# An f32 kernel of two transformer blocks on one core: three edits, in the delta-rule scan, a blanking store's queue, and the order inside an expert's unit

## The chip, the core and the metric

The kernel runs on one core of a Trainium2 chip. A core has TensorE (PE), VectorE (DVE), ScalarE (ACT), GpSimd (POOL) and SyncE (SP), which work on their own instruction lists and wait for each other by semaphores. Transfers between the device memory and the on-chip memory run on 16 DMA engines; SyncE, ScalarE and GpSimd each issue them on a queue of their own. The metric is the time on the device of one execution, in microseconds (us).

## The reference

Everything is float32. Two stacked parts are computed for 512 tokens of width 1024 (and 256 context tokens for the first mixer): a block with two layers (a bidirectional gated DeltaNet mixer, a short convolution mixer, each followed by a mixture of experts with 32 experts, two for each token) and a block with one layer (two other mixers and 64 experts, eight for each token, beside shared ones). Two pieces matter here.

The gated delta rule, per head and in chunks (the kernel's chunks have 128 tokens):

```
kb  = kc * bc
L   = strictly lower part of (kb kc^T) * decay
sol = solve (I + L) sol = [ vc * bc , kb * exp(gc) ]      # u, w
v_new  = u - w s
s_next = s * exp(gc_last) + k_dec^T v_new
o      = (qc * exp(gc)) s + ((qc kc^T) * decay) v_new
```

This is a chain over the chunks, once forth and once back, through the state s. With X = (I + L)^-1 the new values can be had as X (v beta) - (X (k beta exp g)) s, or as X (v beta - beta exp(g) (k s)): the same sum in another order.

An expert, for the tokens routed to it:

```
y = (silu(x @ w1[e]) * (x @ w3[e])) @ w2[e]
```

## The kernel before

The program is a sequence of stages with a barrier between them. Inside a stage the order of each engine's instructions is written out by hand in one function for each engine, and semaphores tie them together.

**Heads stage** (`delta_heads`, run for two groups of four heads, `hg` 0 and 1). TensorE projects keys, queries and values, ScalarE and VectorE do the convolution, silu and norms. Beside that the inverses of the 16 x 16 diagonal blocks of I + L are found: SyncE sends the gates to device memory and back in another layout (L678, L680), later the compacted key products (L686, L689), and at last the inverses (L692, L695). VectorE meets these at `decay_args` (L868, needs the gates) and `inverse` (L883, needs the keys), in the middle of its list; what stands behind them there waits too. For `hg == 0` ScalarE also issues `blank_rows` (L213), one store of 25 MB of zeros to the buffer `expert_rows` in device memory. SyncE waits for it at the stage's end.

**Scan stage** (`delta_scan`, again for two groups). Six steps, of which the first two are over context chunks (no queries there) and four over latent ones; in each step both directions d = 0 and 1 are done, direction by direction, in `bank(d, 0..3)` of PSUM. TensorE's list for a step: `scores` for both directions; `keys_on_state` (k s); `first_level` and three levels of `level_z` and `level_pq`, which build the inverse X; `values` (X times bV); `queries_on_state`; `update` (the state product and the attention product). VectorE forms the lower triangle (L1214), subtracts beta exp(g) (k s) from v beta (L1229, `unseen`), takes part in the levels (L1242, L1245), and at the end copies the new values (L1254), adds to the state (L1258) and to the output (L1263 to L1276) for one direction, then for the other.

**Expert stage** (`sparse_experts_stage`, layers 0, 1 and 2). Tokens are gathered in units of 64 rows, each for one expert. TensorE's list for a unit (`unit`) is: `gate_and_up` for the first half of the hidden columns, then for the second; `turn_a(u, 0)`, the transpose of the first half of the activation, which needs ScalarE's silu (L2049) and VectorE's product (L2095); `turn_x(u + 1, 0)`, half of the transposes of the next unit's tokens; `down_product(u, down, 0)`, which needs ScalarE's copy of the transposed activation (L2056); then `turn_a`, `turn_x` and `down_product` of the second half. ScalarE's list for a unit is silu, copy, silu, copy, the copy of the next tokens, and the issue of two stores of the result (L2072), once VectorE has copied it (L2099). The weights, 6 MB for an expert in layers 0 and 1 and 3 MB in layer 2, come in through SyncE's queue into two sets of buffers.

## Time and profile before

| | us |
|---|---|
| runs, median (lowest to highest) | 4315.12 (4303.99 to 4316.8) |
| profiled execution, own time | 4315.12 |
| its span | 4313.3 |
| TensorE busy | 3396.9 (79%) |
| VectorE busy | 1324.5 (31%) |
| ScalarE busy | 787.0 (18%) |
| GpSimd busy | 734.6 (17%) |
| heads stage, first and second | 161.6 and 148.9 |
| scan stage, first and second | 200.9 and 199.6 |

The span is what the profiler's first and last instruction enclose. A busy share is a mean over stages with very different limits. The page also cuts the span into forty slices of 107.8 us; those of the expert stages of layers 0 and 1 show DMA at 9 tenths and some 410 GB/s, those of the last expert stage TensorE at 9 tenths. The TensorE clock stands beside them: it is granted at one of two levels, and the mean over this execution is 0.876 of the full one.

### The profile page before, as it was taken

Reading aid. Unit: us, or ns where it says so; the run is one execution under the profiler, and the core shown is the slowest. Engines: PE = TensorE matmul, PEld = TensorE weight load, DVE = VectorE, ACT = ScalarE, POOL = GpSimd, SP = SyncE. Lnnn points to the kernel's source line nnn. Section 1 sums busy time; section 2 is a strip of 40 time slices with the busy share of each in tenths; the row PEclk is TensorE's granted clock in tenths of the full one; section 3 lists DMA queues with packets and bytes.
Section 4 is the critical chain, followed back from the end, with each engine's and each line's share of the span. In section 5 each row is a group of like instructions: output and inputs, shape, how many; then the busy total and the mean of one; then the engine's idle time right before and its main releaser. Section 6 shows DMA issues by size and latency. Waiting matters only on the chain. (4 is left out here: it accounts for less than half of the span.)

```text
span 4313.3 us, 61137 instructions
## 1 busy us (share of the span) xinstructions
PE 3396.9 (79%) x22290; PEld 2078.7 (48%) x22291; DVE 1324.5 (31%) x2469; ACT 787.0 (18%) x1815; POOL 734.6 (17%) x795
## 2 busy tenths in 40 slices
PE   4978898886788875994898865986758779999990
PEld 2458758833444442333454432441435446666660
DVE  2465474523100113114010013017445251111116
ACT  1332242210111111000111111110015112222220
POOL 0004204300211110000211110005200023333333
PEclk7989999987899997996999987988668889999995
DMA  7770010024699995324799984330020229998975
GB/s 260 206 162 1 2 47 24 4 96 183 238 418 410 408 377 204 140 97 166 308 397 418 418 355 182 122 117 0 0 71 1 95 107 370 384 364 315 367 294 190
DMA packets 170521, 897.00 MB, mean 208 GB/s; under 512 B 76376, under 2 KB 79002, under 8 KB 124315
## 3 DMA queue, kind: packets, MB, share of 16 engines
q1 hardware_dynamic: 110572, 740.62, 43.2%
q10 hardware_dynamic: 38196, 104.40, 7.9%
q0 software_dynamic: 21632, 50.37, 3.6%
q8 instruction: 76, 1.25, 0.1%
q14 instruction: 45, 0.37, 0.0%
HBM read 834.79 MB, written 82.54 MB: 213 GB/s over the span
## 5 line engine op out<-in xcount | busy, mean ns | idle before, releaser
L1949 PE MATMUL ps<-weight_ring,moe_xT 128*64 128x128 f32 (+1 forms) x2656 | 447.0, 329 | 63.2 <-DMA weight_ring<-in_w_dram 62.3
L1949 PE MATMUL ps<-moe_spare,moe_xT 128*64 128x128 f32 (+1 forms) x2528 | 423.0, 327 | 62.6 <-issue 62.6
L1951 PE MATMUL ps<-weight_ring,moe_xT 128*64 128x128 f32 (+1 forms) x2656 | 447.5, 329 | 0.0
L1951 PE MATMUL ps<-moe_spare,moe_xT 128*64 128x128 f32 (+1 forms) x2592 | 442.5, 331 | 0.0
L2095 DVE TENSOR_TENSOR moe_act<-moe_sg,ps 64x128 f32<-64x128 f32 (+1 forms) x344 | 118.8, 345 | 1024.1 <-ACT moe_sg L2049 1024.1
L1949 PEld LDWEIGHTS ps<-weight_ring,moe_xT 128*64 128x64 f32 x2656 | 332.7, 142 | 207.3 <-DMA weight_ring<-in_w_dram 78.0
L1949 PEld LDWEIGHTS ps<-moe_spare,moe_xT 128*64 128x64 f32 x2528 | 315.1, 141 | 175.7 <-issue 121.0
L1918 POOL COPY moe_xg<-moe_xin 64x1024 f32<-64x1024 f32 x172 | 177.7, 1033 | 1158.7 <-PE ps L1932 868.3
L1951 PEld LDWEIGHTS ps<-weight_ring,moe_xT 128*64 128x64 f32 x2656 | 331.9, 142 | 0.0
L1951 PEld LDWEIGHTS ps<-moe_spare,moe_xT 128*64 128x64 f32 x2592 | 324.5, 142 | 0.0
L2099 DVE COPY moe_y<-ps 128x512 f32<-128x512 f32 x172 | 119.0, 692 | 495.9 <-PE ps L1960 495.7
L1960 PE MATMUL ps<-weight_ring,moe_aT 128*64 128x512 f32 x928 | 237.5, 612 | 26.9 <-ACT moe_aT L2056 13.6
L2049 ACT ACTIVATE moe_sg<-ps 64x128 f32<-64x128 f32 (+1 forms) x344 | 108.1, 314 | 747.7 <-PE ps L1951 716.0
L1960 PE MATMUL ps<-moe_spare,moe_aT 128*64 128x512 f32 x888 | 225.4, 608 | 19.9 <-ACT moe_aT L2056 11.7
L1903 POOL DMA_INDIRECT moe_xin<-hidden,moe_icol x184 | 177.4, 964 | 145.3 <-POOL moe_icol L1899 144.5
L2056 ACT ACTIVATE moe_aT<-ps 128x64 f32<-128x64 f32 (+1 forms) x344 | 84.8, 247 | 574.7 <-PE ps L1942 574.3
L1932 PE MATMUL ps<-base,moe_xg 64*128 64x64 f32 x1336 | 138.0, 225 | 49.7 <-POOL moe_xg L1918 49.7
L2261 PE MATMUL ps<-hT,weight_ring 128*128 128x512 f32 x384 | 171.1, 606 | 5.6 <-DMA weight_ring<-in_w_in_b_dram 3.8
L717 PE MATMUL ps<-delta_hx,weight_ring 128*128 128x512 f32 x384 | 171.7, 600 | 3.5 <-PEq L191 3.5
L2377 PE MATMUL ps<-hT,weight_ring 128*128 128x512 f32 x320 | 141.3, 599 | 2.2 <-PEq L191 1.9
L1942 PEld LDWEIGHTS ps<-base,moe_act 64*128 64x128 f32 x462 | 52.7, 136 | 177.0 <-issue 177.0
L1932 PEld LDWEIGHTS ps<-base,moe_xg 64*128 64x128 f32 x1336 | 109.4, 140 | 50.3 <-issue 50.2
(631 smaller groups left out, 5055.8 us busy)
## 6 DMA issues: line engine op xcount, KB each, us to landing
weight_ring<-in_w_dram SPq DMA_DIRECT2D x96, 2048.0 KB
moe_spare<-in_w_dram SPq DMA_DIRECT2D x92, 2048.0 KB, 12.5
weight_ring<-in_w_exp_gu_dram SPq DMA_DIRECT2D x32, 2048.0 KB
moe_spare<-in_w_exp_gu_dram SPq DMA_DIRECT2D x32, 2048.0 KB
expert_rows<-moe_y ACTq DMA_DIRECT2D x344, 128.0 KB
moe_spare<-in_w_exp_dn_dram SPq DMA_DIRECT2D x16, 2048.0 KB
weight_ring<-in_w_exp_dn_dram SPq DMA_DIRECT2D x16, 2048.0 KB
expert_rows<-delta_o ACTq DMA_DIRECT2D x1, 25088.0 KB, 132.0
```

The costliest lines, as they stand in the source:

```text
L717: last = nc.tensor.matmul(m.ps[:, b, :], w[:, k, h * P:(h + 1) * P], hx[:, k, CT:CT + T], start=(k == 0), stop=(k == KD - 1))
L1903: nc.gpsimd.indirect_dma_start(out=xin[:, b, :], out_offset=None, in_=hidden, in_offset=bass.IndirectOffsetOnAxis(ap=icol[:, b:b + 1], axi ...
L1918: nc.gpsimd.tensor_copy(xg[:], xin[:, b, :]).then_inc(s.x_moved, 1)
L1932: last = nc.tensor.transpose(m.ps[:, 2, k * UR:(k + 1) * UR], xg[:, k * P:(k + 1) * P], m.ident[0:UR, 0:UR])
L1949: nc.tensor.matmul(m.ps[0:UR, half, 0:W], xT[:, k, :], gate[:, k, cols], start=(k == 0), stop=(k == KD - 1))
L1951: last = nc.tensor.matmul(m.ps[UR:P, half, 0:W], xT[:, k, :], up[:, k, cols], start=(k == 0), stop=(k == KD - 1))
L1960: last = nc.tensor.matmul(m.ps[h * UR:(h + 1) * UR, 5, :], aT[:, j, :], down[:, j, h * 512:(h + 1) * 512], start=(j == 0), stop=(j == FC - 1))
L2049: nc.scalar.activation(sg[UR:P, half * W:half * W + W], m.ps[0:UR, half, 0:W], ACT.Silu).then_inc(silu[half], 1)
L2095: nc.vector.tensor_tensor(act_[:, cols], sg[UR:P, cols], m.ps[UR:P, half, 0:W], ALU.mult).then_inc(acted[half], 1)
L2099: nc.vector.tensor_copy(yo[:, b, :], m.ps[:, 5, :]).then_inc(s.y_copied, 1)
L2261: last = nc.tensor.matmul(m.ps[:, 4 * (c % 2) + j, :], w[:, k, q * P:(q + 1) * P], hT[:, k, :], start=(k == 0), stop=(k == KD - 1))
L2377: last = nc.tensor.matmul(m.ps[:, u % 4, :], w[:, k, c0:c0 + P], hT[:, k, :], start=(k == 0), stop=(k == KD - 1))
```

## The change

1. In the scan `keys_on_state` and VectorE's `unseen` are gone. Instead GpSimd forms bK = k beta exp(g), and TensorE multiplies it by the inverse (`make_w`) behind the last level; ScalarE copies the result negated to Z, and `chain` sums X (v beta) and Z s in PSUM. `chain` does values, queries and update for one direction and then for the other; before, each of the three was done for both directions. The buffer bK takes the place of V. `nbege` becomes `bege`.
2. `blank_rows` is issued by SyncE at the start of its list for the first heads stage, not by ScalarE.
3. In an expert's unit `turn_a(u, 0)` stands in the middle of the second half of `gate_and_up`, and `turn_x(u + 1, 0)` behind the first `down_product`.

```
@@ delta_heads, sync
+            if hg == 0:
+                blank_rows(m, sp, p.o[:, 0, :])
             sp.wait_ge(s.gates_moved, 1)
@@ delta_heads, scalar
-            if hg == 0:
-                blank_rows(m, act, p.o[:, 0, :])
@@ delta_scan, tensor
-            def keys_on_state(i, d):
-                e, b, c = S2[d], B[d], cols(order[d][i])
-                pe.wait_ge(e.zero, 1)
-                pe.wait_ge(e.state, i)
...
+            def make_w(i, d):
+                e, b = S2[d], B[d]
+                pe.wait_ge(e.xt, LV * (i + 1))
+                pe.wait_ge(e.bk, i + 1)
+                pe.wait_ge(e.state, i)
                 for h in range(4):
-                    last = nc.tensor.matmul(hd(bank(d, 3), h), p.kT[:, h, c:c + P], hd(b["S"], h),
+                    last = nc.tensor.matmul(hd(bank(d, 3), h), hd(b["bK"], h), hd(b["XT"], h),
                                             start=True, stop=True)
-                last.then_inc(e.k_s, 1)
...
+                last.then_inc(e.w, 1)
+
+            def chain(i, d):
+                e, b, t = S2[d], B[d], order[d][i]
+                pe.wait_ge(e.wcopied, i + 1)
+                pe.wait_ge(e.bv, i + 1)
+                pe.wait_ge(e.zero, 1)
                 for h in range(4):
-                    last = nc.tensor.matmul(hd(bank(d, 0), h), hd(b["XT"], h), hd(b["bV"], h), start=True, stop=True)
+                    nc.tensor.matmul(hd(bank(d, 0), h), hd(b["XT"], h), hd(b["bV"], h), start=True, stop=False)
+                    last = nc.tensor.matmul(hd(bank(d, 0), h), hd(b["Z"], h), hd(b["S"], h),
+                                            start=False, stop=True)
                 last.then_inc(e.vps, 1)
...
                 for d in range(2):
                     scores(i, d)
-                for d in range(2):
-                    keys_on_state(i, d)
...
                 for d in range(2):
-                    values(i, d)
+                    make_w(i, d)
                 for d in range(2):
-                    queries_on_state(i, d)
-                for d in range(2):
-                    update(i, d)
+                    chain(i, d)
@@ delta_scan, scalar
+                for d in range(2):
+                    e, b = S2[d], B[d]
+                    act.wait_ge(e.w, i + 1)
+                    act.wait_ge(e.pq, LV * (i + 1))
+                    nc.scalar.mul(b["Z"], bank(d, 3), -1.0).then_inc(e.wcopied, 1)
@@ delta_scan, gpsimd
+                    nc.gpsimd.tensor_tensor(h3(b["bK"]), h3(p.k[:, t, :]), column(gate(p.bege, t, d), 4, P),
+                                            ALU.mult).then_inc(e.bk, 1)
@@ delta_scan, vector
-                    dve.wait_ge(e.k_s, i + 1)
-                    dve.wait_ge(e.bv, i + 1)
-                    for h in range(4):
-                        j = 8 * d + 4 * hg + h
-                        last = nc.vector.scalar_tensor_tensor(out=hd(b["bV"], h), in0=hd(bank(d, 3), h),
-                                                              scalar=p.nbege[:, t, j:j + 1], in1=hd(b["bV"], h),
-                                                              op0=ALU.mult, op1=ALU.add)
-                    last.then_inc(e.unseen, 1)
...
-                    nc.vector.tensor_copy(b["V"], bank(d, 0)).then_inc(e.vnew, 1)
+                    nc.vector.tensor_copy(b["bK"], bank(d, 0)).then_inc(e.vnew, 1)
@@ sparse_experts_stage, tensor
                 pe.wait_ge(acted[1], u + 1)
-                gate_and_up(gate, up, 1, 0, KD)
+                gate_and_up(gate, up, 1, 0, KD // 2)
                 turn_a(u, 0)
-                turn_x(u + 1, 0)
+                gate_and_up(gate, up, 1, KD // 2, KD)
                 weights_there(2)
                 pe.wait_ge(s.y_copied, u + 1)
                 down_product(u, down, 0)
+                turn_x(u + 1, 0)
                 turn_a(u, 1)
                 turn_x(u + 1, 1)
```

How it moves instructions, at two places. TensorE's list at the end of the scan's first step, before (`x_resident`, `scan_extra` and `modulation` are memory that the scan lends for its buffers; L1043 is the last of the levels, L1065 `values`, L1084 the state product, L996 and L1003 `scores`, L1056 `keys_on_state`, L1019 `first_level`):

```order
L1043 MATMUL ps<-scan_extra 128x64 x4
L1065 MATMUL ps<-x_resident 128x128 x4
L1065 MATMUL ps<-scan_extra 128x128 x4
L1084 MATMUL ps<-x_resident,modulation 128x128 x4
L1084 MATMUL ps<-scan_extra 128x128 x4
L996 MATMUL ps<-delta_masks,delta_g 128x128 x4
L1003 MATMUL ps<-kT 128x128 x4
L996 MATMUL ps<-delta_masks,delta_g 128x128 x4
L1003 MATMUL ps<-kT 128x128 x4
L1056 MATMUL ps<-modulation,kT 128x128 x4
L1056 MATMUL ps<-scan_extra,kT 128x128 x4
L1019 MATMUL ps<-base,x_resident 128x128 x4
```

The same place of the change (L1056 is now `make_w`, L1066 and L1067 the two value products of a head, which alternate four times for each direction; L1080 is the state product, L995 and L1002 `scores`, L1018 `first_level`):

```order
L1056 MATMUL ps<-x_resident 128x128 x4
L1056 MATMUL ps<-scan_extra 128x128 x4
L1066 MATMUL ps<-x_resident 128x128
L1067 MATMUL ps<-modulation,x_resident 128x128
...
L1080 MATMUL ps<-x_resident,modulation 128x128 x4
L1066 MATMUL ps<-scan_extra 128x128
L1067 MATMUL ps<-scan_extra 128x128
...
L1080 MATMUL ps<-scan_extra 128x128 x4
L995 MATMUL ps<-delta_masks,delta_g 128x128 x4
L1002 MATMUL ps<-kT 128x128 x4
L995 MATMUL ps<-delta_masks,delta_g 128x128 x4
L1002 MATMUL ps<-kT 128x128 x4
L1018 MATMUL ps<-base,x_resident 128x128 x4
```

Two groups of W stand ahead of the values, the second direction's values stand behind the first direction's state product, and nothing stands between the last of the scores and `first_level`.

SyncE's list at the start of the first heads stage, before and then in the change:

```order
L678 DMA delta_gates_there<-heads_gates_turned 96x128
L680 DMA heads_gates_by_block<-delta_gates_there 96x8x16
L161 DMA weight_ring<-in_w_in_a_dram 128x4096
L686 DMA delta_k_there<-x_resident 128x12x16
L689 DMA heads_k_by_block<-delta_k_there 96x256
```

```order
L213 DMA expert_rows<-delta_o 64x98x1024
L679 DMA delta_gates_there<-heads_gates_turned 96x128
L681 DMA heads_gates_by_block<-delta_gates_there 96x8x16
L161 DMA weight_ring<-in_w_in_a_dram 128x4096
L687 DMA delta_k_there<-x_resident 128x12x16
L690 DMA heads_k_by_block<-delta_k_there 96x256
```

The store stands ahead of both legs of the gates and of all that follows on this queue in the stage.

## Rows read from the trace of the kernel before

**Rows 1.** Windows (us, length, busy us of engines, clock, DMA share, GB/s).
```profile
145.00:306.60 161.60, 132.22 (x441) 76.24 (x442) 97.56 (x132) 64.41 (x90) 1.36 (x2) 0.93 0.92 206
507.50:656.40 148.90, 134.32 (x441) 76.85 (x442) 97.54 (x132) 64.41 (x90) 1.39 (x1) 0.96 0.17 51
1200.00:1300.00 100.00, 81.14 (x568) 45.12 (x566) 9.92 (x19) 14.66 (x34) 15.19 (x21) 0.93 1.01 417
3700.00:3800.00 100.00, 96.93 (x1217) 69.96 (x1215) 18.78 (x44) 22.85 (x72) 32.53 (x45) 1.00 0.99 366
```

**Rows 2.** The blanking store: the instructions of L213, and landing.
```profile
L213 ACTq DMA_DIRECT2D expert_rows<-delta_o x1: 752/752/752, 145.0 to 145.0; - x1
...
DMA to landing us min/median/max: 132.0/132.0/132.0
```

**Rows 3.** Timeline of PE, context step (start, length, [idle before, releaser]).
```profile
331.09 1.11 PE L1065 MATMUL ps<-x_resident 128*128 128x128 f32 x8
...
335.52 1.16 PE L1084 MATMUL ps<-scan_extra 128*128 128x128 f32 x8 [1.38 <-DVE scan_extra L1254]
336.52 1.06 PE L996 MATMUL ps<-delta_masks,delta_g 128*128 128x128 f32 x8
337.41 1.06 PE L1003 MATMUL ps<-kT 128*128 128x128 f32 x8
```

**Rows 4.** Timeline of PE, end of a latent step.
```profile
433.23 1.16 PE L1084 MATMUL ps<-scan_extra 128*128 128x128 f32 x8 [3.42 <-DVE scan_extra L1254]
...
439.43 1.06 PE L996 MATMUL ps<-delta_masks,delta_g 128*128 128x128 f32 x8
```

**Rows 5.** Timeline of SP in the first heads stage.
```profile
235.02 0.38 SPq L686 DMA_DIRECT2D delta_k_there<-x_resident  x1
275.96 0.31 SPq L689 DMA_DIRECT2D heads_k_by_block<-delta_k_there  x1
```

**Rows 6.** Timeline of DVE in the first and the second heads stage.
```profile
246.89 1.21 DVE L868 TENSOR_TENSOR modulation<-heads_gates_by_block 96x1024 f32<-96x1024 f32 x1
...
281.20 1.22 DVE L883 TENSOR_TENSOR modulation<-modulation,heads_k_by_block 96x1024 f32<-96x1024 f32 x1 [14.88 <-DMA heads_k_by_block<-delta_k_there]
...
612.18 1.21 DVE L868 TENSOR_TENSOR modulation<-heads_gates_by_block 96x1024 f32<-96x1024 f32 x1
...
631.67 1.22 DVE L883 TENSOR_TENSOR modulation<-modulation,heads_k_by_block 96x1024 f32<-96x1024 f32 x1
```

**Rows 7.** Timeline of ACT in the scan, a copy of one bank.
```profile
411.92 0.60 ACT L1146 ACTIVATE scan_extra<-ps 128x512 f32<-128x512 f32 x1 [0.37 <-PE ps L1031]
```

**Rows 8.** Timeline of DVE, end of the same latent step.
```profile
428.96 0.69 DVE L1258 TENSOR_TENSOR modulation<-modulation,ps 128x512 f32<-128x512 f32 x1 [2.88 <-PE ps L1084]
...
440.52 0.69 DVE L1190 SCALAR_TENSOR_TENSOR modulation<-ps,delta_masks 128x512 f32<-128x512 f32 x1 [1.48 <-PE ps L996]
```

**Rows 9.** Timeline of PE, one unit of the last expert stage.
```profile
3803.10 0.27 PE L1949 MATMUL ps<-moe_spare,moe_xT 128*64 128x128 f32 x1
...
3806.69 0.27 PE L1942 MATMUL ps<-base,moe_act 64*128 64x64 f32 x1
...
3807.37 1.08 PE L1960 MATMUL ps<-moe_spare,moe_aT 128*64 128x512 f32 x4 [0.15 <-ACT moe_aT L2056]
...
3809.88 0.27 PE L1949 MATMUL ps<-moe_spare,moe_xT 128*64 128x128 f32 x1
```

**Rows 10.** Timeline of ACT, the same unit and the next.
```profile
3804.33 1.14 ACTq L2072 DMA_DIRECT2D expert_rows<-moe_y  x2
3805.61 0.27 ACT L2049 ACTIVATE moe_sg<-ps 64x128 f32<-64x128 f32 x1 [2.85 <-PE ps L1951]
...
3812.73 0.27 ACT L2049 ACTIVATE moe_sg<-ps 64x128 f32<-64x128 f32 x1 [3.20 <-PE ps L1951]
```

**Rows 11.** Timeline of DVE, the same unit.
```profile
3805.91 0.29 DVE L2095 TENSOR_TENSOR moe_act<-moe_sg,ps 64x128 f32<-64x128 f32 x1 [1.83 <-ACT moe_sg L2049]
```

**Rows 12.** Groups of POOL by form, 3545 to 4217 us (busy us, mean ns).
```profile
L1918 POOL COPY moe_xg<-moe_xin 64x1024 f32<-64x1024 f32 x97 | 100.1, 1032 | 362.5 <-PE ps L1932 274.1 <-issue 88.4
```

More of the change, by code:

```diff
@@ L206, in rows_of, with blank_rows @@
     return w[:, c0:c0 + n].rearrange("(k p) n -> p k n", p=P)
-def blank_rows(m, eng, zeros):
+def blank_rows(m, sp, zeros):
     rows = m.expert_rows[E1 * UR:(UNITS2 + SENDS - 1) * UR, :].rearrange("(u p) d -> p u d", p=UR)
-    eng.dma_start(rows, across(zeros[0:UR, :], UNITS2 + SENDS - 1 - E1)).then_inc(m.rows_blank, 16)
+    sp.dma_start(rows, across(zeros[0:UR, :], UNITS2 + SENDS - 1 - E1)).then_inc(m.rows_blank, 16)
 class ModTiles:
@@ L630, in _ @@
             dve.wait_ge(s.beta, 1)
-            link(nc.vector.scalar_tensor_tensor(out=p.nbege[:], in0=p.beta[:], scalar=-1.0, in1=p.egc[:],
-                                                op0=ALU.mult, op1=ALU.mult))
+            link(nc.vector.tensor_tensor(p.bege[:], p.beta[:], p.egc[:], ALU.mult))
             for i in range(2, job.n):
@@ L952, in delta_scan @@
     B = [{nm: spare[d * 10 + i] for i, nm in enumerate(names)} for d in range(2)]
-    ev = ("gcb kk qk argA argB expA expB lower attn bv kdec lm inv0 turned0 xt0 z zcopied pq xt xx "
-          "k_s unseen vps vnew q_s o_s o_add a_v o_done s_ps s_scaled state zero")
+    ev = ("gcb kk qk argA argB expA expB lower attn bv bk kdec lm inv0 turned0 xt0 z zcopied pq xt xx "
+          "w wcopied vps vnew q_s o_s o_add a_v o_done s_ps s_scaled state zero")
     S2 = [st.sem(ev, "f"), st.sem(ev, "b")]
@@ L1075, in queries_on_state @@
                     last.then_inc(e.q_s, 1)
-            def update(i, d):
-                e, b, t = S2[d], B[d], order[d][i]
                 pe.wait_ge(e.vnew, i + 1)
@@ L1081, in update @@
                 if i < steps - 1:
-                    pe.wait_ge(e.unseen, i + 1)
                     for h in range(4):
-                        last = nc.tensor.matmul(hd(bank(d, 3), h), hd(b["kd"], h), hd(b["V"], h),
+                        last = nc.tensor.matmul(hd(bank(d, 3), h), hd(b["kd"], h), hd(b["bK"], h),
                                                 start=True, stop=True)
@@ L1089, in update @@
                     for h in range(4):
-                        last = nc.tensor.matmul(hd(bank(d, 2), h), hd(b["A"], h), hd(b["V"], h),
+                        last = nc.tensor.matmul(hd(bank(d, 2), h), hd(b["A"], h), hd(b["bK"], h),
                                                 start=True, stop=True)
@@ L1141, in _ @@
                         elif i >= 1:
-                            act.wait_ge(e.pq, LV * i)
+                            act.wait_ge(e.vps, i)
                         src, dst = bank(d, 0), b["Z"]
@@ L1156, in _ @@
                         pool.wait_ge(e.vps, i)
-                        pool.wait_ge(e.s_ps, i)
+                        if i < steps:
+                            pool.wait_ge(e.s_ps, i)
+                        if lat_count(i):
+                            pool.wait_ge(e.a_v, lat_count(i))
                     nc.gpsimd.tensor_tensor(h3(b["bV"]), h3(p.v[:, t, :]), column(gate(p.beta, t, d), 4, P),
                                             ALU.mult).then_inc(e.bv, 1)
+                    nc.gpsimd.tensor_tensor(h3(b["bK"]), h3(p.k[:, t, :]), column(gate(p.bege, t, d), 4, P),
+                                            ALU.mult).then_inc(e.bk, 1)
                     nc.gpsimd.tensor_tensor(h3(b["kd"]), h3(p.k[:, t, :]), column(gate(p.ekd, t, d), 4, P),
@@ L3133, in build @@
         nt = NCT + NT
-        p.cum, p.ncum, p.g, p.egc, p.ekd, p.egl, p.beta, p.nbege = [
-            dsb(g, [P, nt, 16]) for g in ("cum", "ncum", "g", "egc", "ekd", "egl", "beta", "nbege")]
+        p.cum, p.ncum, p.g, p.egc, p.ekd, p.egl, p.beta, p.bege = [
+            dsb(g, [P, nt, 16]) for g in ("cum", "ncum", "g", "egc", "ekd", "egl", "beta", "bege")]
         p.onorm = a["onorm_a"][0]
```

16 lines of the change are left out of this document (2 added, 14 removed).

## The prediction

> **What bounds the kernel now.** I read the page first (shares, the forty slices, the chain), then one window per stage, then in each of three stages the timeline of the engine that ends last. The chain of waits reaches back only through the residual stage at the end, so it says nothing on the changed places. The windows do [rows 1]. The stage that makes the heads runs twice with the same work: once over 161.6 us (the first) and once over 148.9 us (the second). Only in the first are the DMA engines 0.92 busy, because one 25 MB store is under way; it is issued at 145.0 and lands after 132.0 us [rows 2]. The expert stages differ: in layer 0 the DMA engines are at 1.01 and move 417 GB/s while TensorE is 81% busy, so weights set the pace there (layer 1 reads the same); in the last layer TensorE is 97% busy, so every gap on TensorE lengthens it. In the scan the cadence is TensorE's: a group of four f32 matmuls with two passes each takes 0.894 us from start to start, and the next step starts when the second direction's state product has gone out [rows 3, 4].
>
> **Part A, the blanking store moves from ScalarE's queue to SyncE's.** It removes 0.75 us of issue on ScalarE, which waits there anyway. On SyncE it stands ahead of the gates' round trip, one weight tile, the keys' round trip and the inverses' round trip. In the trace the store is on another queue and still slows them: the keys' first leg, issued at 235.02, lets the next be issued only at 275.96, when the store is nearly over [rows 5]. VectorE feels only the last of it: from its decay arguments to its product with the keys it takes 281.20 - 246.89 = 34.3 us, against 631.67 - 612.18 = 19.5 us in the second run [rows 6]. If SyncE's queue serves in order, the gates' file lands no earlier than the store, 145 + 132 = 277, and the gates are back at about 280 with one more short leg. VectorE then stalls at the decay arguments, 33 us, and 19.5 us later, at 299.5, comes to the product that now starts at 281.2: +18.3 us. While it stalls, TensorE gets one projection ahead, which takes away a wait of some 3 us behind it. The keys' two legs, behind the weight tile that is now issued at 280 too, land at about 294, before VectorE asks. So +15, with 0 (the queues are served alike) and 25 (the keys come late as well) as ends.
>
> The Trainium skill, "DMA: Bandwidth & Descriptors", section "Issuing engines are not separate DMA queues", says that issuing from several engines saves only the issue time on the sequencer. By that alone part A would be 0. The same page, "Queues, rings and completion order", has one ring per queue row and engine, consumed in ring order, with a round robin between rows, and the keys' leg of 41 us beside the store agrees with a share per packet. No row shows a small transfer behind a big one on the same queue; I go by the second section.
>
> **Part B, the scan.** Before, the keys' product with the state is subtracted ahead of time (8 scalar-tensor-tensor operations per step), and one product gives the values. After, the step builds W at its end. It loses 2 groups ahead of the inverse and gains 2 for W, and each direction's value product takes 16 matmuls where it took 8: 32 to 34 groups in a latent step. The two groups that go stood before a wait: TensorE would otherwise idle until VectorE's lower triangle is there, so their 1.8 us give nothing, nor do the removed VectorE operations.
> - Context steps, 2 per scan. Time 0 is the first value product [rows 3]. The second update is now at 335.52 - 331.09 = 4.43 and the next step's scores at 5.43. After: W of both directions (0 and 0.94), ScalarE's copy of a bank, 0.60 [rows 7], to 1.9; products of direction one to 3.85; VectorE's copy (0.69, as its add of the same shape in [rows 8]) to 4.6; its update at 4.7; products of direction two 5.6 to 7.55, because they stand behind it; copy to 8.3; update at 8.4; scores at 9.35. That is +3.9 each, +15.6 for four.
> - Latent steps with a successor, 3 per scan. The query products now hide the copy. Direction two's update comes 1.24 us later (state of direction one at 430.2 instead of 428.96). Before, however, TensorE idles 3.42 us ahead of this update and its clock then drops: the five groups from 433.23 to 439.43 take 6.20 us instead of 4.47 [rows 4], and VectorE waits 1.48 us for the last [rows 8]. After, the gap is about 1 us, as short as the 1.38 of [rows 3] behind which no group is slow. So 1.24 - 1.73 = -0.5 each, -3 for six; if the clock drops all the same +1.2 each, if VectorE's elementwise work also gets shorter -1.5.
> - The last step of a scan has no update: 3.9 less the 1.4 us gap that it already has, +2.5, +5 for two.
> - New gap: with the two groups gone, TensorE idles some 2 us ahead of the inverse in each of 12 steps, then 1 us more. That lies between the gap of 1.38, which cost nothing, and 3.42, which cost about 1.73 every time. I take a drop in 3 or 4 of 12, +6 (0 to 21).
>
> Sum of B: 15.6 - 3 + 5 + 6 = +24, from 8 to 45. VectorE's bege instead of nbege is one small operation for another.
>
> **Part C, the order in an expert's unit.** The transpose of the first activation half moves from behind 32 matmul pairs to behind 24, and the next token transposes move from behind it to behind the first down product. In the last layer a unit takes 3809.88 - 3803.10 = 6.78 us [rows 9]. The activation half is not ready early: ScalarE issues the previous unit's two row stores first, so its silu starts at 3805.61, 2.51 us into the unit, or at 2.85 (3812.73, in a unit that starts at 3809.88) [rows 10]; in the stretch the two kinds are about equally many. VectorE's product then starts at 2.81 and takes 0.29 [rows 11], and TensorE sees it at 3.17 or 3.51, mean 3.34. Today TensorE comes at 3.59, so nothing waits. With a pitch of 0.109 per pair, it would come at 23 x 0.109 + 0.21 = 2.72. Stall: 0.62. Then one transpose, eight pairs to 4.4, the down product with no wait (0.15 saved), the token transposes, the second activation transpose at 5.8 (ready at 5.1), the last down product at 6.4, the unit's end at 7.30: +0.52. With 97 units [rows 12] that is +50, from 0.36 x 97 = 35 (all silus early) to 0.75 x 97 = 73 (all late, and a switch of shapes that isn't free). In layers 0 and 1 a pair takes twice as long, silu is ready long before TensorE comes, and DMA is the bound: 0. What is queued behind the waiting transpose is everything on TensorE, and ScalarE and VectorE have nothing to do meanwhile.
>
> **Sum.** 15 + 24 + 50 = 89 us on the profiled execution, 4315.12 (span 4313.3 and 1.8 outside it), which is also the median shown: 4404.
>
> **Rivals.**
> 1. The queues are served alike, A is 0: 4389. For it: the store already slows the others from another queue. Against it: 41 us for a 96 KB leg looks like a share per packet, which needs the small packets to be at the head of their own queue. 0.13.
> 2. The clock drops in every new gap of the scan, 12 x 1.73 instead of 6, and the latent steps keep theirs too, +10: 4404 + 15 + 10 = 4429. For it: the gap of 2 us is followed by 0.5 of work and 1 us more. 0.12.
> 3. Not slower: the interleaving works as a cover. If the silu were ready 2.72 us into a unit, TensorE would save the 0.15 before the down product and a switch of 0.1, 0.25 x 97 = 24, and with the clock kept in the scan and A at 0 the rest is +10 to +18. That is 4301 to 4309. It decides from ScalarE's issue of the row stores ending before 1.9 us; it ends at 2.37 (3805.47) [rows 10], and nothing in the change moves it. 0.04.
> 4. The stall is only half as long, because TensorE's loads for the second half are fetched over it: C 25, 4379. 0.08.
>
> The forecast keeps 0.63. A measurement of this kernel can tell about 0.3% (13 us) from no change. Range 4362 to 4440: it takes in rivals 1, 2 and 4 and leaves out the third and the sum of all high ends. Faster 0.02, same 0.03, slower 0.95.
>
> **What the changed profile would show.** A: a wait of VectorE for the gates' DMA at its decay arguments, some 33 us, and none for the keys; the first heads stage about 15 us longer, the second unchanged. B: TensorE's last idle before a latent update about 1 us, scores 9.3 us after W in context steps, each scan 12 us longer. C: in the last expert layer waits of TensorE's activation transpose on VectorE, 97 times about 0.6 us, where there are next to none, and windows of 100 us with TensorE near 90%; layers 0 and 1 equal. I am wrong if the heads stage is unchanged, if the last layer's unit stays under 7.0 us, or if layer 0 or 1 moves by over 5 us.

## The result, and the profile of the changed kernel

The changed kernel takes 4378.06 us (median of 4 runs, 4372.6 to 4379.88), the kernel before 4312.45 us in the same comparison: ratio 1.0152, 95% interval 1.0133 to 1.0172, or +65.6 us. The forecast was 4404, +89. The sign, the mechanisms of A and C and the range held; the terms of B and C were each off by 12 us, in opposite directions, and B had a cost that the forecast lacked. The profiled execution took 4371.59 us (span 4369.5 us).

The first view is again one window per stage. Columns: start and end, length, busy us of TensorE, of its weight loads, of VectorE, ScalarE and GpSimd, the granted clock, the DMA share, GB/s. Of the changed kernel, in this order: the first and the second heads stage, the first and the second scan, the stage behind them (gating and output norm), layers 0 and 1 with their expert stages, all of the last layer from its routing on, 100 us of its units:

```profile
139.70:313.10 173.40, 137.05 (x441) 78.57 (x441) 97.60 (x132) 64.39 (x89) 1.39 (x1) 0.89 0.88 192
533.10:679.20 146.10, 131.55 (x441) 75.76 (x442) 97.56 (x132) 64.42 (x90) 1.38 (x2) 0.98 0.17 52
313.10:533.10 220.00, 192.36 (x1569) 188.26 (x1569) 97.15 (x195) 58.93 (x141) 95.06 (x85) 0.94 0.01 1
679.20:898.60 219.40, 192.43 (x1568) 188.12 (x1569) 97.43 (x194) 58.90 (x142) 94.83 (x84) 0.94 0.00 1
898.60:1102.00 203.40, 150.22 (x425) 76.88 (x425) 64.14 (x146) 21.63 (x38) 0.00 (x0) 0.82 0.37 144
1120.50:2047.20 926.70, 731.55 (x3924) 369.77 (x3925) 158.46 (x259) 113.67 (x248) 95.21 (x126) 0.88 0.71 285
2065.80:3185.10 1119.30, 860.84 (x4520) 436.02 (x4520) 276.99 (x428) 143.07 (x326) 186.53 (x159) 0.86 0.55 223
3455.90:4369.50 913.60, 705.53 (x8222) 499.24 (x8222) 239.97 (x455) 171.72 (x526) 276.64 (x349) 0.92 0.77 287
3700.00:3800.00 100.00, 89.06 (x1133) 64.73 (x1131) 17.50 (x41) 21.09 (x67) 29.40 (x41) 1.00 0.97 368
```

The same view of the kernel before, for stages that [rows 1] leaves out: the scans, the stage behind them, layer 0, layer 1, the last layer:

```profile
306.60:507.50 200.90, 178.25 (x1472) 174.29 (x1472) 108.07 (x242) 51.97 (x129) 80.63 (x72) 0.95 0.00 1
656.70:859.40 202.70, 179.76 (x1472) 175.77 (x1472) 108.24 (x242) 51.79 (x130) 80.63 (x72) 0.94 0.01 1
859.40:1067.50 208.10, 154.53 (x425) 77.60 (x425) 64.14 (x146) 21.63 (x38) 0.00 (x0) 0.80 0.36 142
1086.00:2021.00 935.00, 735.67 (x3924) 376.41 (x3924) 158.27 (x259) 113.52 (x248) 95.37 (x126) 0.88 0.70 282
2039.90:3169.50 1129.60, 869.09 (x4520) 445.06 (x4520) 276.92 (x428) 142.82 (x326) 187.00 (x159) 0.85 0.55 221
3437.00:4313.00 876.00, 712.53 (x8222) 503.84 (x8222) 240.14 (x455) 171.82 (x526) 276.88 (x349) 0.91 0.80 299
```

(The table of the kernel before gives its second scan as 199.6 us; its trace has 202.70, and that is used here.) By stage: first heads stage +11.8, scans +19.1 and +16.7, last layer +37.6, together +85, near the 89 of the forecast. But the stages that the change doesn't touch gave back 29: -5.3 ahead of the first heads stage, -3 in the second (clock 0.98 against 0.96), -4.7 behind the scans (0.82 against 0.80), -8 and -10 in layers 0 and 1 (and +3 ahead of the last layer's routing). The number of instructions is the same there. This is how 85 becomes 56 between the two profiled executions; between the medians it is 66.

How much of the 29 belongs to the change can be asked of the traces of all fourteen kernels (the two here and the twelve below). The stretch ahead of the first heads stage took 139.5 to 144.5 us in the others, so the 145.0 of the kernel before is the upper end of a spread. Layer 1 took 1118.9 to 1131.1 us in the ten kernels without part B's W, so its -10 can be spread too. Layer 0 looks different: it took 926.7 to 930.5 us in the four kernels that have W (this one, `b_alone`, `w_filled`, `w_three`) and 932.0 to 939.3 us in the ten without. The stage behind the scans took 201.5 to 204.9 and 204.3 to 208.1. So some 6 us in layer 0 and some 3 behind the scans seem to come with W, in stages that it doesn't touch. With one trace of each kernel this is not settled, and why it is so is not shown.

**Part A in the trace.** SyncE's queue, timeline:

```profile
139.71 0.73 SPq L213 DMA_DIRECT2D expert_rows<-delta_o  x1
152.38 91.82 SPq L679 DMA_DIRECT2D delta_gates_there<-heads_gates_turned  x1
269.98 0.33 SPq L681 DMA_DIRECT2D heads_gates_by_block<-delta_gates_there  x1
```

and VectorE:

```profile
272.08 1.22 DVE L867 TENSOR_TENSOR modulation<-heads_gates_by_block 96x1024 f32<-96x1024 f32 x1 [27.07 <-DMA heads_gates_by_block<-delta_gates_there]
...
288.39 1.22 DVE L882 TENSOR_TENSOR modulation<-modulation,heads_k_by_block 96x1024 f32<-96x1024 f32 x1
```

The reader is to see three things against [rows 5, 6]. The issue of the gates' first leg alone takes SyncE 91.82 us, where an issue takes 0.3 to 0.5. The second leg goes out at 269.98, 0.2 us after the store's landing (139.71 + 130.1). And VectorE waits at the decay arguments (27.07) and no longer at the product with the keys.

**Part B in the trace.** TensorE at the end of a latent step and the start of the next, in a stretch that answers [rows 4]:

```profile
455.57 1.16 PE L1080 MATMUL ps<-scan_extra 128*128 128x128 f32 x8
...
461.96 1.06 PE L1008 MATMUL ps<-qT,kT 128*128 128x128 f32 x8
465.46 0.63 PE L1018 MATMUL ps<-base,x_resident 128*128 128x128 f32 x4 [2.44 <-DVE x_resident L1216]
467.09 0.92 PE L1018 MATMUL ps<-base,scan_extra 128*128 128x128 f32 x4 [1.00 <-DVE modulation L1216]
467.81 1.92 PE L1030 MATMUL ps<-x_resident 128*128 128x128 f32 x8
469.52 1.62 PE L1030 MATMUL ps<-scan_extra,modulation 128*128 128x128 f32 x8
```

The idle of 3.42 ahead of update two is gone, and with it the slow groups behind it. But the gap ahead of the inverse (L1018) is now 2.44 and then 1.00, and there the first groups behind it (L1030) take 1.92 and 1.62 instead of 1.06: the clock has dropped. That is so in 11 of the 12 steps; by the starts of the groups, against their usual pitch of 0.89, it costs about 15.5 us together. Before, the slow stretches behind the six gaps of 3.42 cost about as much, 15.3 us: 1.6 and 1.7 in two steps and 2.9 to 3.1 in the other four. One of the four, in the kernel before:

```profile
821.23 2.08 PE L1084 MATMUL ps<-scan_extra 128*128 128x128 f32 x8 [3.42 <-DVE scan_extra L1254]
823.10 1.91 PE L1090 MATMUL ps<-scan_extra 128*128 128x128 f32 x8
824.81 1.91 PE L996 MATMUL ps<-delta_masks,delta_g 128*128 128x128 f32 x8
826.51 1.36 PE L1003 MATMUL ps<-kT 128*128 128x128 f32 x8
```

The slow stretches moved, they did not go.

**Part C in the trace.** TensorE's waits from the first to the last unit of the last layer (total us, times, longest), changed kernel:

```profile
PE ps L1930 <- DVE moe_act L2084: 62.8, 96, 1.4
PE ps L1948 <- DMA weight_ring<-in_w_exp_dn_dram: 0.6, 1, 0.6
```

and before:

```profile
PE ps L1960 <- ACT moe_aT L2056: 11.6, 73, 0.3
PE ps L1960 <- DMA weight_ring<-in_w_exp_dn_dram: 5.5, 2, 4.3
PE ps L1942 <- DVE moe_act L2095: 0.6, 2, 0.4
```

96 waits of 0.65 us at the transpose, as forecast. The idle of 11.6 ahead of the down product is gone, as forecast too (0.15 per unit). The 97 units' first transposes lie 700.0 us apart, from first to last, against 662.6: +37.4 us, 0.39 per unit, not 0.52. One part of the difference is in these rows: the waits for the down weights, 5.5 us before, are all but gone. That wait also varies: in the seven other kernels below that leave the units alone, the same stretch takes 662.7 to 669.6 us, so the trace of before is the shortest of eight, and part C costs between 30 and 37 us by this measure.

### The profile page after: what moved, and what is told of

Read it like the earlier page. It is cut to its first block and busy times, and to the rows that moved or that the text cites. A ratio compares the mean times of both kernels' runs of the same rounds, so it can differ in the third digit from the quotient of the medians.

```text
span 4369.5 us, 61453 instructions
## 1 busy us (share of the span) xinstructions
PE 3399.4 (78%) x22482; PEld 2085.0 (48%) x22483; DVE 1303.1 (30%) x2373; ACT 801.2 (18%) x1839; POOL 762.1 (17%) x819
## 5 line engine op out<-in xcount | busy, mean ns | idle before, releaser
L1937 PE MATMUL ps<-weight_ring,moe_xT 128*64 128x128 f32 (+1 forms) x2656 | 460.7, 329 | 65.0 <-DMA weight_ring<-in_w_dram 64.1
L1937 PE MATMUL ps<-moe_spare,moe_xT 128*64 128x128 f32 (+1 forms) x2528 | 448.9, 333 | 78.4 <-issue 78.4
L1939 PE MATMUL ps<-moe_spare,moe_xT 128*64 128x128 f32 (+1 forms) x2592 | 467.9, 336 | 0.0
L1939 PE MATMUL ps<-weight_ring,moe_xT 128*64 128x128 f32 (+1 forms) x2656 | 461.2, 329 | 0.0
L1937 PEld LDWEIGHTS ps<-weight_ring,moe_xT 128*64 128x64 f32 x2656 | 326.3, 141 | 208.2 <-DMA weight_ring<-in_w_dram 80.5
L1939 PEld LDWEIGHTS ps<-weight_ring,moe_xT 128*64 128x64 f32 x2656 | 325.1, 141 | 0.0
L1930 PE MATMUL ps<-base,moe_act 64*128 64x64 f32 x462 | 86.6, 234 | 62.8 <-DVE moe_act L2084 62.8
## 6 DMA issues: line engine op xcount, KB each, us to landing
expert_rows<-delta_o SPq DMA_DIRECT2D x1, 25088.0 KB, 130.1
```

The costliest lines, as they stand in the source:

```text
L1937: nc.tensor.matmul(m.ps[0:UR, half, 0:W], xT[:, k, :], gate[:, k, cols], start=(k == 0), stop=(k == KD - 1))
L1939: last = nc.tensor.matmul(m.ps[UR:P, half, 0:W], xT[:, k, :], up[:, k, cols], start=(k == 0), stop=(k == KD - 1))
```

## The experiments

All times are differences of medians, each against the kernel before on the same chip; the twelve kernels ran in three sets of four, beside which the kernel before had medians of 4310.73, 4305.79 and 4310.21.

### Each part alone

`a_alone`: the store heads SyncE's list, nothing else changes.

> The kernel before with part A alone: the blanking store heads SyncE's list instead of ScalarE's. Theory 1 (the small transfers wait behind the store on the same queue, and each part stays in its own stage): VectorE waits about 27 us for the gates at its decay arguments and no longer for the keys, the first heads stage is 10 to 12 us longer than before, everything else as before: +8 to +15 us. Rival (in the changed kernel some unchanged stages together read 23 us shorter; one of the parts causes that): if part A does, by leaving ScalarE's queue empty, this kernel is up to 12 us faster than before and its stages from the expert layers on are shorter.

Measured: 4323.27, ratio 1.0025 (1.0007 to 1.0043), +12.5. First heads stage 173.3 us at DMA share 0.88, second 149.1, and 28.6 us of wait at the decay arguments. The rival falls: layers 0 and 1 keep 933.5 and 1130.7 us.

`b_alone`: the scan, bk and bege.

> The kernel before with part B alone: the scan with W, per-direction ends, and bege. Theory 1 (TensorE's clock drops behind the new gap ahead of the inverse in most of the 12 steps, and the context steps pay for the serial end): scans 32 us longer together, nothing else moved: +28 to +36 us. As forecast before the result (drops in 3 or 4 of 12): +24. Rival (part B also shortens unchanged stages by up to 23 us): +10.

Measured: 4336.07, ratio 1.0054 (1.0034 to 1.0074), +25.3. Its trace shows scans of 220.7 and 219.3 us, +36.4 together (32 expected), and then

```profile
891.90:1094.70 202.80, 149.02 (x424) 75.97 (x425) 64.12 (x146) 21.61 (x38) 0.00 (x0) 0.83 0.37 145
```

where before had 208.10 us at 0.80: 5.3 us less for the same 424 or 425 matmuls, all of it in TensorE's busy time. So theory 1 holds for the scan. The time lies below its range because stages that it doesn't touch are shorter: by 5.3 us here, by 4.7 in layer 0 (930.5 against 935.2) and by 7.4 in layer 1 (1122.2 against 1129.6). The rival, part B shortening unchanged stages, is thereby not refuted but too large: it had 23 us, and only the first two of the three are beyond the spread of the kernels without W. Part C alone, which starts this stage with an untouched scan behind it, has 205.2 us at 0.82; no run shows why this stage's time varies.

`c_alone`: the expert unit.

> The kernel before with part C alone: the activation transpose behind 24 of 32 pairs, the token transposes behind the first down product. Theory 1: last expert layer +37 us (0.38 per unit for 97 units), layers 0 and 1 unchanged: +33 to +41. As forecast before the result: +50. Rival (the new order also brings the weights of layers 0 and 1 forward, which would be the shorter unchanged stages): +15 to +25, with layers 0 or 1 over 5 us shorter.

Measured: 4338.1, ratio 1.006 (1.004 to 1.008), +27.4, below the 33 to 41 of theory 1, though the interval (17 to 34) reaches it; its units lie 695.7 us apart, +33.1 against the trace of before and +26 to +33 against the eight traces with the old order. Layers 0 and 1: 935.7 and 1127.7 us, so that rival falls, and the forecast's 50 too. The three times add up to 65.2 where the changed kernel shows 65.6: no interaction of the parts shows, though the intervals of the four measurements leave room for one of some 15 us.

### The store where no DMA runs

`store_in_scan`:

```
 heads0, ScalarE: -   blank_rows(m, act, p.o[:, 0, :])
 scan0, SyncE:    +   blank_rows(m, sp, p.o[:, 0, 512:1024])   # two stores of 512 columns
 heads stages:    -   sp.wait_ge(m.rows_blank, 16)
                  +   if hg == 1: sp.wait_ge(m.rows_blank, 32)
```

> The kernel before with the blanking store issued by SyncE at the start of the first scan, as two stores of 512 columns each (from a part of the zero buffer that the first scan doesn't write); its completion is waited for at the end of the second heads stage. Theory 1 (the store slows the small round trips of the first heads stage wherever it is queued): the first heads stage falls from 161.6 to about 149 us, as the second has it, VectorE no longer waits 14.9 us for the keys, and the scan, in which no DMA runs, keeps its 206 us: -12 us. Rival (the first heads stage is longer for another reason, such as its first weight tiles): 0 us. Second rival (a store of 25 MB read from SBUF slows the engines' own access in the scan): the scan longer by 5 us or more.

Measured: 4291.99, ratio 0.9957 (0.9941 to 0.9973), -18.7. Its first scan and its first heads stage:

```profile
287.90:490.50 202.60, 179.90 (x1472) 175.94 (x1473) 108.24 (x242) 52.09 (x129) 80.56 (x73) 0.94 0.64 128
141.80:287.90 146.10, 131.55 (x441) 75.77 (x441) 97.55 (x132) 64.39 (x89) 1.38 (x1) 0.98 0.17 52
```

The heads stage falls from 161.6 to 146.1, and the scan with a DMA share of 0.64 beside it takes 202.6, where before has 200.9 and 202.7 without (the 206 of the expectation stands in neither row). So the store cost 13 to 15 us already before the change (the second heads stage, with no store beside it, took 148.9), and both rivals fall. The whole is 7 us more than the 12 expected.

### What the new gap costs

`w_filled`: part B alone, with the two groups of keys on state put back between the scores and the inverse; nothing uses their result.

> Part B alone, with the two groups of keys on state put back ahead of the inverse as work whose result is used by nothing. Theory 1 (the gap that the two groups left lets TensorE's clock drop in 11 of 12 steps; in part B alone the slow groups behind it add up to 13.6 us): the groups behind the inverse's first transposes take 1.06 us each again, the steps start no later since VectorE's lower triangle sets that, and the kernel is 11 to 14 us faster than with part B alone: +10 to +15 against before. Rival (the drops come from something else, such as the change of shapes): as part B alone, +25. Second rival (the two groups now cost their own time): +25 to +45.

Measured: 4314.8, ratio 1.0028 (1.0017 to 1.0038), +9.0 by the medians: 16 us faster than part B alone by the medians and 11 by the ratios, with 96 more matmul records per scan. Its two scans:

```profile
302.40:516.40 214.00, 197.30 (x1665) 193.17 (x1665) 96.96 (x195) 58.81 (x141) 94.78 (x85) 0.97 0.00 1
664.20:874.80 210.60, 194.46 (x1665) 190.07 (x1665) 96.83 (x195) 58.91 (x142) 94.55 (x84) 0.99 0.01 1
```

The granted clock is 0.97 and 0.99, where the changed kernel's scans have 0.94. The same place as above:

```profile
451.82 0.63 PE L1018 MATMUL ps<-base,x_resident 128*128 128x128 f32 x4 [0.65 <-DVE x_resident L1226]
453.45 0.63 PE L1018 MATMUL ps<-base,scan_extra 128*128 128x128 f32 x4 [1.00 <-DVE modulation L1226]
453.92 1.06 PE L1030 MATMUL ps<-x_resident 128*128 128x128 f32 x8
```

The idle is 0.65 where it was 2.44, and the group behind it is at full speed; in 10 of 12 steps no group behind the inverse is slow. Both scans together fall from 440.0 to 424.6 us, close to what the slow groups cost. (The two steps that are still slow stand behind gaps of 1.56 and 1.98 us; gaps of 1.46 and 1.98 in the other scan are followed by none. So the length of one gap doesn't decide it alone.) Theory 1 holds, both rivals fall. What remains of B is the price of W and of the serial end without the clock: in the second scan a latent step takes 35.78 us from inverse to inverse, a context step 32.9 or 33.0.

### The order at a step's end

`keys_per_dir`: the kernel before, one edit.

```
-  for d in range(2): values(i, d)
-  for d in range(2): queries_on_state(i, d)
-  for d in range(2): update(i, d)
+  for d in range(2):
+      values(i, d); queries_on_state(i, d); update(i, d)
```

> The kernel before with only the order at a step's end changed: values, queries, update of direction one, then of direction two; no W, the keys' product stays ahead of the inverse. Theory 1 (the gain of part B is this order, its cost is W): a latent step loses the 3.42 us of idle and the slow groups behind it, update two comes at about 6.6 us after the first value product instead of 9.0, context steps as before within 0.3: -2.4 - 1.7 = -4 for each of 6 latent steps, -20 to -28 in all. Rival (VectorE's output work sets the pace, and update two only moves its wait): -5 to +5.

Measured: 4278.35, ratio 0.9937 (0.9919 to 0.9954), -27.4. End of a latent step:

```profile
387.92 1.06 PE L1073 MATMUL ps<-scan_extra,qT 128*128 128x128 f32 x8
389.92 1.16 PE L1084 MATMUL ps<-scan_extra 128*128 128x128 f32 x8 [0.94 <-DVE scan_extra L1252]
390.91 1.06 PE L1090 MATMUL ps<-scan_extra 128*128 128x128 f32 x8
```

The idle ahead of update two is 0.94 instead of 3.42, and every latent step with a successor takes 32.6 us from inverse to inverse where it took 36.4 to 37.8; only the first groups of each scan are slow, as in the kernel before. The per-direction order is the gain in part B, and W more than eats it.

`w_three`: part B alone, but with the order of before at the step's end.

> Part B with W, but with the order of before at a step's end: values of both directions, queries of both, updates of both. Theory 1 (W costs, the per-direction order saves, and the two are independent): a latent step gets back the idle ahead of update two, since VectorE copies the second direction's values only after adding the first state, which comes 3.5 us later than in part B alone: latent steps 3 us or more longer than in part B alone, context steps within 0.3 of it, +40 to +50 against before. Rival (the longer value product covers VectorE's work, so the order no longer matters with W): +20 to +27, as part B alone.

Measured: 4359.89, ratio 1.0113 (1.0096 to 1.013), +49.7. Its scans take 231.7 and 228.1 us, latent steps of the first one 42.5, 39.8 and 42.3 us with 3.14 us of idle ahead of update two. The context steps came out 1 to 2 us shorter than in part B alone (32.4 to 33.4 us), where they were expected within 0.3. The order is worth 27 us without W and 24 with it, which is the same within the intervals, so the rival falls.

### What makes part C cost what it costs

`c_act` and `c_tokens`: half of part C each.

```
 c_act:     gate_and_up(.., 1, 0, KD // 2); turn_a(u, 0); gate_and_up(.., 1, KD // 2, KD); turn_x(u + 1, 0); down_product
 c_tokens:  gate_and_up(.., 1, 0, KD); turn_a(u, 0); down_product(u, down, 0); turn_x(u + 1, 0); turn_a(u, 1)
```

> Half of part C: only the first activation transpose moves, behind 24 of 32 pairs; the token transposes stay ahead of the first down product. Theory 1 (the stall at the transpose is 0.60 a unit, the 0.15 ahead of the down product goes, and 7 to 8 us of waits for down weights are hidden by the longer units): 0.45 to 0.55 a unit for 97 units less 8, +35 to +45. Rival (the other half of part C is what costs): +5 or less.

> The other half of part C: only the next token transposes move, behind the first down product. Theory 1 (by the trace of part C alone the second down product starts 1.81 us behind the first where it was 1.60, and the 0.41 us of token transposes no longer hide the copy that the first one waits for): TensorE idles 0.5 ahead of the down product, the unit is 0.2 longer, +10 to +20. Rival (fewer changes between kinds of product save 0.1 a unit): -10 to 0.

Measured: c_act 4370.62, ratio 1.014 (1.0123 to 1.0157), +60.4; c_tokens 4331.59, ratio 1.005 (1.0033 to 1.0067), +21.4. The transposes of their 97 units lie 721.0 and 684.3 us apart, +58.4 and +21.7, so the times are those of the units. Token transposes alone come out a little above theory 1's 20, with the wait it named (11.6 us before):

```profile
PE ps L1960 <- ACT moe_aT L2056: 38.1, 94, 0.4
```

The activation transpose alone comes out 15 to 25 us above its theory. The wait is as expected (57.4 us, 96 times); what was wrong is that the new order saves nothing elsewhere. From the early transpose to the second down product TensorE takes 3.18 us, against 2.28 plus 0.87 for eight pairs in the order of before: the 0.15 saved ahead of the down product seems to go on one more change between kinds of product (no run isolates such a change). In the changed kernel the same stretch takes 2.89 (3820.33 to 3823.22, below), since the token transposes now lie in one piece around the second activation transpose, and the eight pairs cover the copy that in c_tokens holds the down product back:

```profile
3820.33 0.24 PE L1930 MATMUL ps<-base,moe_act 64*128 64x64 f32 x1 [0.67 <-DVE moe_act L2084]
3821.43 1.03 PE L1948 MATMUL ps<-weight_ring,moe_aT 128*64 128x512 f32 x4
3822.39 0.46 PE L1920 MATMUL ps<-base,moe_xg 64*128 64x64 f32 x4
...
3822.75 0.41 PE L1920 MATMUL ps<-base,moe_xg 64*128 64x64 f32 x4
3823.22 1.08 PE L1948 MATMUL ps<-weight_ring,moe_aT 128*64 128x512 f32 x4
```

The halves cost 82 us apart and 27 together.

`late_send` and `c_late_send`: ScalarE issues a unit's row stores behind the next unit's first silu; the first is the order of before, the second part C.

```
-  gate_silu(u, 0); move_a(u, 0); gate_silu(u, 1); move_a(u, 1); move_x(u + 1); send(u)
+  move_a(u, 0); gate_silu(u, 1); move_a(u, 1); move_x(u + 1); gate_silu(u + 1, 0); send(u)
```

> The kernel before with one order changed in the expert units: ScalarE issues a unit's two row stores behind the next unit's first silu instead of ahead of it. Theory 1 (ScalarE's issue is what makes the first activation half late, but in the order of before only the 0.15 us ahead of the down product depend on it): the unit 6.78 to 6.65 us, -8 to -13 us. Rival (the issue now delays the copy of the turned activation, which the down product waits for): 0 to +15.

> Part C alone, with ScalarE's row stores issued behind the next unit's first silu. Theory 1 (TensorE's 0.6 us wait at the first activation transpose is ScalarE's issue of the row stores ahead of the silu): the wait is gone, silu starts about 1.95 us into the unit, but the copy of the turned activation is behind the issue and the down product waits up to 0.35: unit 6.65 to 6.9 us, -10 to +12 against before, so 15 to 37 us faster than part C alone. Rival (the chain silu, product, transpose is too short a cover by itself): the waits stay near 0.6 and it is +27 as part C alone.

Measured: late_send 4319.43, ratio 1.0033 (1.002 to 1.0046), +13.6; c_late_send 4317.74, ratio 1.0023 (1.0008 to 1.0039), +12.0, so 15 us faster than part C alone. TensorE's waits in c_late_send:

```profile
PE ps L1960 <- DMA weight_ring<-in_w_exp_dn_dram: 8.2, 2, 5.4
PE ps L1960 <- ACT moe_aT L2057: 8.1, 32, 0.7
PE ps L1942 <- DVE moe_act L2097: 3.9, 9, 0.5
```

58.1 us of wait at the transpose have become 3.9, which settles that ScalarE's issue of the row stores makes the stall. Its most frequent unit takes 6.6 us where before has 6.78, yet the 97 lie 669.2 us apart, no less than in the eight traces with the old order (662.6 to 669.6). The waits for down weights are back (8.2 us; units of 12.5 and 14.8 us at these places), and a third of the units takes 6.9 to 7.3 us; what holds those I can't name. In late_send the units are as before (663.9), and the first theory's gain is absent: the wait for ScalarE's copy ahead of the down product grew from 11.6 to 18.8 us, as its rival says, but the units did not get longer. So the +13.6 isn't in the last layer; layers 0 and 1 read 4.1 and 1.5 us longer, and the profiled execution (4314.4) is one of the kernel's fastest, so the rest stays open.

### The two edits that gained

`both_gains`: store_in_scan and keys_per_dir in one kernel.

> The kernel before with the two edits that gained: the blanking store in the first scan (-19 alone) and the per-direction order at a step's end without W (-27 alone). Theory 1 (different stages, they add): -43 to -49 against before, about 4260. Rival (the first scan, now shorter and with the store beside it, is slowed by the store, or the store isn't over before the second heads stage's round trips): -27 to -38, with the second heads stage longer than 149 us.

Measured: 4268.07, ratio 0.9897 (0.9876 to 0.9918), -42.1 by the medians, 1 us short of theory 1. The first heads stage takes 147.8 us, the first scan 187.3 with the store beside it at a DMA share of 0.69, the second scan 187.0 without it, the second heads stage 148.1: no sign of the rival. It is faster than both kernels, than the changed one by about 108 us (65.6 and 42.1, each against before in its own runs).

## Why the prediction was right or wrong

- **The sum.** The changed places cost about 85 us in the trace, 89 were forecast, but that agreement is two misses that cancel: B's scans too cheap by 12, C too dear by 12. In time the three parts are worth 12.5, 25.3 and 27.4, and the total came out 26 below the forecast, since 29 us (in the profiled pair) came back in stages that had no term in the sum. The prediction gave unchanged stages zero width; some 9 us of the 29 seem to come with W, and most of the rest is within the spread of the other traces.
- **Part A: held, 3 us too high.** The small transfers waited behind the store on its queue, and the first rival (A at 0) falls. The gates came 132.4 us into the stage, where 135 was forecast. VectorE needed 16.3 us from the decay arguments to the product with the keys, not 19.5, since ScalarE's next copy was nearly ready after the stall (a wait of 2.56 us in place of 5.74). So the product with the keys moved by 12.5 us where 18.3 was forecast, and the 3 us that the forecast took off behind it came out under 1. The Trainium skill, "DMA: Bandwidth & Descriptors", section "Queues, rings and completion order", has one ring per queue and engine, consumed in ring order, and 269.98 after 269.8 agrees. By the Trainium skill, "DMA: Bandwidth & Descriptors", section "Issuing engines are not separate DMA queues", taken alone, part A would be 0. Part A alone measured +12.5 (3 to 19), and the measurement decides.
- **Part B, context steps: the tail held, the front was missed.** Scores came 9.35 us after W (349.13 - 339.78), forecast 9.3. But a step starts its inverse 7.5 us after its scores where it took 5.95. The prediction had VectorE's work ahead of the inverse only shrink. In the rows, it is GpSimd's new third product per direction that is in VectorE's way:

```profile
352.62 1.40 DVE L1206 TENSOR_TENSOR x_resident<-diagonal_inverses,delta_masks 128x512 f32<-128x512 f32 x1
353.94 1.52 DVE L1206 TENSOR_TENSOR scan_extra<-diagonal_inverses,delta_masks 128x512 f32<-128x512 f32 x1
...
352.43 1.04 POOL L1160 TENSOR_TENSOR scan_extra<-k,delta_bege 128x512 f32<-128x512 f32 x1
353.43 1.49 POOL L1162 TENSOR_TENSOR scan_extra<-k,delta_ekd 128x512 f32<-128x512 f32 x1
```

  Both of VectorE's products took 0.68 before, with GpSimd idle beside them from 338.87 on; now the first ends 0.6 us after GpSimd's product (353.47) and GpSimd's next, 1.49 instead of 1.04, ends 0.9 after VectorE's first. The step that failed is "VectorE's bege instead of nbege is one small operation for another", which left out bK on GpSimd. It is 1.5 us in this step; in w_filled's second scan, which has no clock drop, the context steps are 5.5 and 4.1 longer than before (32.9 and 33.0 against 27.4 and 28.9), of which the tail is 3.9: some 4 us for the four. The first step of a scan, which the forecast left out, adds 2.5 us for the two. The Trainium skill, "SBUF — State Buffer", section "SBUF: two separate sides", has VectorE operations with two SBUF inputs and GpSimd operations that read SBUF exclude each other for a whole instruction, and the four rows agree. No run removes bK alone, so the cause rests on these rows and on w_filled, where the two products take 1.39 and 1.52 as well.
- **Part B, the new gap: mis-sized.** Forecast: 3 or 4 drops in 12, 6 us. It was 11, about 15.5 us, and w_filled's scans got 15.4 back. The first half of rival 2 happened. Its other half didn't: no latent step keeps its old slow groups. The gap came out at 2.1 to 3.8 us, not 2, and with the 1 us that follows it in a latent step it was nearer to the row of 3.42 than to that of 1.38, by which I took the smaller price. And the price of the gap of 3.42 was itself misread: "about 1.73 every time" is the figure of one step, [rows 4], and the six steps have 1.6 to 3.1, 2.5 on average.
- **Part B, latent steps.** Forecast: -0.5 each before the new gap. Measured: +0.5 in all for six with it, and 7.7 of that is the new gap, so -1.2 each without it. That is 1.24 less the 2.5 of the bullet above: the mechanism is right, and the term 1.73 was too small. Here W's cost and the gain of the per-direction order meet, and the experiments separate them, in time: -27 for the order alone (keys_per_dir), +50 for W alone (w_three).
- **Part C: right in mechanism, mis-sized.** The term 0.52 per unit was +0.62 of stall less 0.10. The stall was 0.65 as idle; counted as the forecast counts it, from the start of the last pair to the start of the transpose, it was 0.71. Common units came out at 7.05 and 7.3 to 7.5 us, where 7.14 and 7.53 follow from the forecast's two ends; the difference is the change of kinds saved by the token transposes (3.18 against 2.89 above), which I had set at nothing. The second miss is the units that wait for down weights: before, one takes 13.67 us and one 7.76, and in the changed kernel they have melted into the longer units, some 7 us given back. How much this is depends on the execution: the eight traces with the old order differ by 7 us in it. Rival 4's number (25) was near the 27 of part C alone, but its reason wasn't: the stall is whole. Rival 3 fell as it said, by the silu's time.
- **Signs named in advance.** 27 us for the gates (33 forecast), none for the keys; the first heads stage 11.8 longer (15); the last idle before the latent update gone; scores 9.35 after W; TensorE at 89.06 in a window of 100 us; the last layer's unit at 7.3. By its own bound the prediction is wrong on layers 0 and 1, which moved by 8 and 10 us, both faster. In part A alone they kept theirs within 1.7 us; in part C alone they moved by +0.5 and -1.9.

## What to carry to other kernels

Look for where a gain is bundled with its cost: here the order per direction alone gains 27 us and W loses some 50, and the two together are a loss of 25. A price read from one occurrence (1.73 us behind one gap) should be read from all of them (1.6 to 3.1 in six). Work taken off an engine ahead of a wait only lengthens its idle, and can cost the clock behind it. When an engine off the path gets one more operation, look at which of the others share its time.

## What the runs showed of the hardware that I had not expected

- Two groups of matmuls whose result nothing uses, ahead of a wait, took 15.4 us off the two scans (11 to 16 us off the kernel), by keeping TensorE's granted clock at its upper level (2.4 GHz) in 9 more of 12 steps.
- Behind a 25 MB store on its own queue, an issue on SyncE took 91.82 us (93.44 in part A alone); the issuing engine itself was held, not only the transfer.
- In a context step two f32 products of VectorE took 1.40 and 1.52 us in place of 0.68 while GpSimd's products ran beside them, and GpSimd's took 1.49 in place of 1.04.
- The stage behind the scans took 201.5 to 208.1 us in these traces with the same instructions, at a granted clock of 0.80 where it took longest and 0.83 at 202.8. Single runs of the kernel before went from 4291.9 to 4319.0 us, so a few us in one pair of traces are no finding.
- 25 MB stored from SBUF beside the scan cost the scan nothing (187.3 against 187.0 us).
